# An encoder trunk on eight cores: the first FFN's first three chunks multiplied together, and the split ring's second half moved over query and key buffers

### What does this kernel compute?

```python
for layer in range(DEPTH):
    i = layer // 2
    if layer % 2 == 0:
        h = h + even_mixer(rmsnorm(h, ev_norm[i]), ...)
    else:
        h = h + odd_mixer(rmsnorm(h, od_norm[i]), ...)
    h = h + swiglu(rmsnorm(h, ffn_norm[layer]), ffn_w_gate[layer], ffn_w_up[layer], ffn_w_down[layer])
return rmsnorm(h, final_norm)

def swiglu(h, w_gate, w_up, w_down):
    return (jax.nn.silu(h @ w_gate) * (h @ w_up)) @ w_down
```

### What does the change do?

Three things change. First, the chunks `u0` 0, 1 and 2 are multiplied together: for each of the eight input tiles, as it arrives, its products with all three chunks, in three PSUM banks; chunks 2 and 3 use banks 6 and 7 instead of 2 and 3, and 2 and 3 are left to the residual. Second, the squares are no longer added up by GpSimd: TensorE sums each of their four parts with the matrix of ones between the chunks' tiles, into bank 5. Third, `wf_hi`/`wf_lo` and the prefetch area `w_early` swap places in SBUF, so that the ring's second half lies over the query and key buffers of the attention instead of its transposed scores; its first use waits for the last `B` projection and the last scores of kind A instead of the last attention output, and the first four chunks' splits move from slots `eo` 6, none, `eo` 7 and `u0` 0 to slots `eo` 3, 4, 5 and 6.

```diff
@@ -108,6 +108,7 @@
 HILO = 4
 RING = 4
 RING_FIRST = HILO // 2
+TOGETHER = 3
 WIDE = [c for c in SPLIT if c >= U0]
 WIDE_NO = {c: n for n, c in enumerate(WIDE)}
 
@@ -183,8 +184,8 @@
 
     before, n = raw_before(c), WIDE_NO[c]
     after = 0 if before is None else SLOT_OF[before] + 2
-    after = max(after, SLOT_OF[WIDE[n - RING]] + 2 if n >= RING else AT["u0", 0] - 3 + n)
-    return max(after, SLOT_OF[c] - 3)
+    after = max(after, SLOT_OF[WIDE[n - RING]] + 2 if n >= RING else AT["u0", 0] - 6 + n)
+    return max(after, SLOT_OF[c] - 3) if n >= RING else after
 
 
 SPLIT_AT = {}
@@ -296,12 +297,12 @@
         own_hid = sb("own_hid", [NQ, 2, S])
         fin_gain = o[:].rearrange("p k w -> p (k w)")[:, 0:S]
         xo = o[:].rearrange("p k w -> p (k w)")[:, S:2 * S].rearrange("p (k n) -> p k n", n=NQ)
-        w_early = sb("w_early", [P, CHUNKS_IN[EARLY] * 8 * P])
         second_ring = ExitStack()
         with second_ring:
             wf_hi = allocate(second_ring, "wf_hi", [P, RING - RING_FIRST, 8 * P], F32R)
             wf_lo = allocate(second_ring, "wf_lo", [P, RING - RING_FIRST, 8 * P], F32R)
         w_ring2 = sb("w_ring2", [P, CHUNKS_IN[RING2] * 8 * P])
+        w_early = sb("w_early", [P, CHUNKS_IN[EARLY] * 8 * P])
 
         ffn0 = ExitStack()
         with ffn0:
@@ -408,6 +409,10 @@
             if phase == "d0" and down_pair(i) is not None:
                 return [("od", down_pair(i), 4 + 2 * (down_pair(i) % 2))]
             return []
+
+        def feed_bank(i):
+
+            return i + 4 if i in (2, 3) else i % 8
 
         def parts(c):
 
@@ -523,9 +528,8 @@
                 pe.wait_ge(sq_summed, 3)
                 mm(ps[:, 3, :], ones, sq[:, 0, :], start=True, stop=True).then_inc(ss_done, 1)
 
-            def residual_norm(name):
-                n = ("f0", "od").index(name)
-                pe.wait_ge(acc_done, 3 * n + 3)
+            def residual_norm():
+                pe.wait_ge(acc_done, 3)
                 pe.wait_ge(o_act, 8)
                 pe.wait_ge(o_dve, 8)
                 for a in range(2):
@@ -663,6 +667,22 @@
                 w = raw(c)[:, 2 * j * n:2 * (j + 1) * n]
                 mm(ps[0:NQ, bank, 0:n], lhs, w[:, 0:n], start=first, stop=final)
                 return mm(ps[NQ:P, bank, 0:n], lhs, w[:, n:2 * n], start=first, stop=final)
+
+            def first_chunks(c):
+
+                pe.wait_ge(w_lo_ready, SPLIT_NO[c + TOGETHER - 1] + 1)
+                for k in range(KT):
+                    pe.wait_ge(xb_low, k + 1)
+                    for n in range(TOGETHER):
+                        last = pair_product(ps[:, feed_bank(n), :], tile(c + n, k), xb0[:, k, :, :], k == 0, k == KT - 1)
+                        if k == KT - 1:
+                            last.then_inc(chunk_used, 1)
+                    if k % 2 == 1:
+                        pe.wait_ge(sqb_done, k // 2 + 1)
+                        for a in range(2):
+                            last = mm(ps[:, 5, 0:W], ones, sq_b[:, k // 2, a * W:(a + 1) * W], start=(k == 1 and a == 0),
+                                      stop=(k == KT - 1 and a == 1))
+                last.then_inc(ss_done, 1)
 
             def use(phase, i):
 
@@ -738,14 +758,16 @@
                     q, part = divmod(i, 4)
                     if part == 0 and q >= 2:
                         pe.wait_ge(gate_sum, q - 1)
-                    if part == 2 and q >= 2:
-                        pe.wait_ge(up_done, q - 1)
-                    if i == 7:
+                    if part == 2 and q:
+                        pe.wait_ge(up_done, max(q - 1, 1))
+                    if i == 5:
                         pe.wait_ge(root_done, ROOT_AT["f0"])
+                    if i == 0:
+                        first_chunks(c)
+                    if i < TOGETHER:
+                        return
                     for k in range(KT):
-                        if i == 0:
-                            pe.wait_ge(xb_low, k + 1)
-                        last = pair_product(ps[:, i % 8, :], tile(c, k), xb0[:, k, :, :], k == 0, k == KT - 1)
+                        last = pair_product(ps[:, feed_bank(i), :], tile(c, k), xb0[:, k, :, :], k == 0, k == KT - 1)
                 elif phase == "d0":
                     for j in range(8):
                         m, k = divmod(8 * i + j, FT)
@@ -846,8 +868,8 @@
                     use(*SLOTS[s])
                 if SLOTS[s] == ("cq", 1):
                     first_norm()
-                if SLOTS[s] in (("u0", 1), ("c", 1)):
-                    residual_norm({"u0": "f0", "c": "od"}[SLOTS[s][0]])
+                if SLOTS[s] == ("c", 1):
+                    residual_norm()
                 if SLOTS[s] == ("u1", 3):
                     own_norm()
                 if SLOTS[s] == ("d1", 1):
@@ -871,8 +893,8 @@
                 if parts_free(c):
                     act.wait_ge(chunk_used, parts_free(c))
                 if c >= U0 and RING_FIRST <= WIDE_NO[c] < RING:
-                    act.wait_ge(o_act, 8)
-                    act.wait_ge(o_dve, 8)
+                    act.wait_ge(chunk_used, after_chunk("B", 15))
+                    act.wait_ge(score_done, 3 * RANK["A", 3] + 3)
                 copy(parts(c)[0], raw_to_split(c)).then_inc(w_hi_ready, 1)
 
             def root(dst, bank, n, name, width):
@@ -939,7 +961,7 @@
             def up_lows(q):
                 act.wait_ge(chunk_used, after_chunk("u0", 4 * q + 3))
                 act.wait_ge(gate_sum, q + 1)
-                b = 4 * (q % 2) + 2
+                b = feed_bank(4 * q + 2)
                 copy(by_low[:], ps[:, b:b + 2, W:2 * W]).then_inc(up_low_done, 1)
 
             def hidden_high(q):
@@ -1078,7 +1100,7 @@
                     swapped(1, W)
                 if phase == "u0" and i % 4 == 1:
                     if i == 1:
-                        root(rms_b[:], 7, W, "f0", DM)
+                        root(rms_b[:], 5, W, "f0", DM)
                     gate_lows(i // 4)
                 if ffn_pair(s, 2, 1) is not None:
                     gate_silu(ffn_pair(s, 2, 1))
@@ -1494,11 +1516,10 @@
 
             def residual(name, j):
 
-                n = ("f0", "od").index(name)
-                pool.wait_ge(sqb_done, 4 * n + j + 1)
+                pool.wait_ge(sqb_done, 4 + j + 1)
                 if j:
                     if j > 1:
-                        pool.wait_ge(acc_done, 3 * n + j - 1)
+                        pool.wait_ge(acc_done, j - 1)
                     tt(sq_b[:, 0, :], sq_b[:, 0, :], sq_b[:, j, :], add).then_inc(acc_done, 1)
 
             def own_scaled(j):
@@ -1556,7 +1577,7 @@
                 for name, j, bank in residual_groups(s):
                     if name == "od":
                         own_scaled(j)
-                    residual(name, j)
+                        residual(name, j)
                 if phase == "u0" and i in (22, 26, 30, 34):
                     pool.wait_ge(bias_landed, 16)
                     pool.wait_ge(cmask_landed, 16)
```

### Where does the old version spend its time?

The page is one execution under the profiler, slowest core; times in us unless marked ns, Lnnn a source line. Parts: engine busy times, 40 slices in busy tenths (PEclk is TensorE's granted clock), DMA queues, the critical chain, the costliest instruction groups (busy, mean ns, idle before and its releaser), DMA issues.

```text
span 471.7 us, 7339 instructions; the slowest of 8 cores (469.8 to 471.7 us)
## 1 busy us (share of the span) xinstructions
PE 437.4 (93%) x2750; PEld 349.0 (74%) x2750; DVE 272.2 (58%) x446; ACT 225.4 (48%) x401; POOL 69.6 (15%) x73
## 2 busy tenths in 40 slices
PE   1897999899999987999999999999989999899994
PEld 0575887576767887999999999999979894333531
DVE  1768635646545246799988886666566662311101
ACT  2632465474755236756766664565555542401201
POOL 1443101523334202050000000011100000000000
PEclk9997999999999997999999999999999999999998
DMA  7974312220105658999998788977599997999992
GB/s 190 336 216 131 91 47 73 86 71 2 44 14 211 211 193 248 334 335 338 315 365 254 212 249 248 316 242 222 212 294 327 345 321 226 321 336 348 320 323 74
DMA packets 33602, 106.61 MB, mean 226 GB/s; under 512 B 3936, under 2 KB 5728, under 8 KB 33568
## 3 DMA queue, kind: packets, MB, share of 16 engines
q1 hardware_dynamic: 32832, 104.85, 69.8%
q10 hardware_dynamic: 736, 1.31, 0.8%
HBM read 105.88 MB, written 0.26 MB: 225 GB/s over the span
## 4 chain that ended last, share of the span: by engine, by line
PE 79%; DVE 10%; ACT 4%; issue 3%; DMA 2%; POOL 1%; SPq 0%; ACTq 0%; DVEq 0%; POOLq 0%
PE ps L508 25%; PE ps L664 13%; PE ps L509 11%; DVE w_lo L1139 3%; PE ps L733 3%; PE ps L501 3%; PE ps L502 3%; PE ps L503 3%; PE ps L570 2%; PE ps L562 2%; DMA x_all<-in_xT 2%; PE ps L589 2%; PE ps L770 2%; PE ps L723 2%; PE ps L665 1%
## 5 line engine op out<-in xcount | busy, mean ns | idle before, releaser
L508 PE MATMUL ps<-xb,w_hi 128*128 128x368 f32 x240 | 72.5, 370 | 3.1 <-DVE xb L1243 3.1
L508 PE MATMUL ps<-xb,wf_hi 128*128 128x368 f32 x240 | 69.4, 361 | 0.5 <-DVE xb L1243 0.5
L509 PE MATMUL ps<-xb,w_lo 128*128 128x184 f32 x240 | 60.6, 253 | 0.0
L509 PE MATMUL ps<-xb,wf_lo 128*128 128x184 f32 x240 | 59.2, 247 | 0.0
L508 PEld LDWEIGHTS ps<-xb,w_hi 128*128 128x128 f32 x240 | 46.7, 194 | 4.3 <-DVE xb L1243 2.9
L1139 DVE TENSOR_TENSOR w_lo<-w_raw,w_hi 128x512 fp32r<-128x512 f32 (+2 forms) x37 | 37.1, 1009 | 19.7 <-ACT w_hi L866 19.6
L509 PEld LDWEIGHTS ps<-xb,w_lo 128*128 128x128 f32 x240 | 47.5, 198 | 0.0
L509 PEld LDWEIGHTS ps<-xb,wf_lo 128*128 128x128 f32 x240 | 45.9, 191 | 0.0
L508 PEld LDWEIGHTS ps<-xb,wf_hi 128*128 128x128 f32 x240 | 45.1, 188 | 0.7 <-DVE xb L1243 0.7
L866 ACT ACTIVATE w_hi<-w_raw 128x512 fp32r<-128x512 f32 (+2 forms) x37 | 27.1, 740 | 15.9 <-PE ps L503 7.5
L501 PE MATMUL ps<-xn_hi,w_hi 128*128 128x512 f32 (+1 forms) x48 | 21.7, 453 | 12.3 <-DVE xn_lo L1338 12.3
(11 more groups left out here) (267 smaller groups left out, 995.7 us busy)
## 6 DMA issues: line engine op xcount, KB each, us to landing
w_early<-in_w_u SPq DMA_DIRECT2D x36, 512.0 KB, 14.2
w_early<-in_w_d SPq DMA_DIRECT2D x24, 512.0 KB, 11.7
w_raw<-in_w_u SPq DMA_DIRECT2D x19, 512.0 KB, 10.3
w_early<-in_w_c SPq DMA_DIRECT2D x12, 512.0 KB, 7.3
w_raw<-in_w_d SPq DMA_DIRECT2D x11, 512.0 KB, 9.2
w_late<-in_w_u SPq DMA_DIRECT2D x10, 512.0 KB, 17.4
w_raw<-in_w_B SPq DMA_DIRECT2D x16, 256.0 KB, 2.7
w_raw<-in_w_eo SPq DMA_DIRECT2D x8, 512.0 KB, 5.0
```

The costliest lines, as they stand in the source:

```text
L508: mm(halves(dst[:, 0:2 * n], n), lhs[0], pair, start=first, stop=False, skip_group_check=True)
L509: return mm(dst[:, 0:n], lhs[1], pair[:, 0, :], start=False, stop=final, skip_group_check=True)
```

### How fast was the old version?

| what | value |
|---|---|
| time, median of 3 runs | 473.98 us (473.53 to 474.74) |
| profiled execution | 473.46 us, span 471.7 us on the slowest core |
| spans of the 8 cores | 469.8 to 471.7 us |
| busy | TensorE 93%, VectorE 58%, ScalarE 48%, GpSimd 15% |
| chain that ended last | TensorE 79%, VectorE 10%, ScalarE 4% |
| granted TensorE clock, mean of core 3 | 0.981 |

### Faster or slower?

New time over old: 1.0099, so slower.

The changed kernel is slower: 478.26 and 478.47 us against 473.0 to 474.74 us for the kernel before, a ratio of 1.0099 with a 95% interval of 1.007 to 1.0128, so about 4.7 us. (In some executions, three of the changed kernel's five among them at 493.91 to 495.64 us, the cores of a whole die are stretched; all times compared here are of executions without that, or of cores of dies without it.) The profiled execution took 478.26 us.

What follows compares the result with a forecast made beforehand. The prediction took TensorE to bound the kernel where the change acts. A gain of about 3 us, a stall of about 4 us and 2.5 us from half clock made it 3.5 us slower: 477.5 us, range 473.5 to 480.0.

Steps and rivals of the forecast that it cites:

- The stall: In the fifth output projection chunk, TensorE waits about 4 us for VectorE's output copy, at about 168 us, not 162.64.
- the landing of the second chunk: Before VectorE's output copy: the second chunk lands near 165 us, then its copy and subtraction take 1.0 and 1.2 us.
- The projection, said to work without a gap: At the end of the attention output projection, TensorE was said to work without a gap, a stage with no slack.
- The half clock: Rest of the output projection, after the TensorE wait: half clock for some 6 us, costing 2.5 us more.
- The gain: Start of first FFN: three chunks end near 185.5 us, not 190.5; of 5 us, 1.8 given back, about 3 remain.
- Where the gain comes from: Start of first FFN: multiplying three chunks by each arriving tile fills TensorE's gaps, where the clock had fallen to 0.53.
- The sum: Whole kernel: -3 + 4 + 2.5 = 3.5 us slower, 477.5 us.
- That all of it reaches the end: From the change to the kernel's end: the whole 3.5 us slowdown reaches the end, since TensorE stays the bound.

### Why was the prediction right, and where its steps were off?

The main cause of the slowdown is the new place of the first four weight splits (ScalarE's rounding copy and VectorE's subtraction). They stand ahead of the copies that deliver head pair 6 to the output projection, in engines that work in order, and the first of them waits for a weight chunk that lands only at 163.5 us on the slowest core. TensorE therefore stands still for 2.7 to 5.9 us in the fifth projection chunk, a stage with no slack, and its clock falls to half behind (or within) that gap. With the splits alone moved early and the old products kept, the kernel took 479.3 to 483.2 us against 474.2 to 475.9 us for the kernel before on the same chip (ratio 1.0123); with the new products kept and the splits two slots later, behind the copies, it took 474.68 us against 475.73 us, with that stall at nothing. Multiplying three chunks together is not what costs.

- *The stall.* The prediction put VectorE's output copy at about 168 us and the stall at about 4 us. Measured on the slowest core: copy at 168.11 us, stall 4.43 us. The size was right, the step to it was not quite: the prediction let the landing of the second chunk set the copy, but the second chunk had landed before its split's turn came. What sets it is the first chunk's landing: on every core the copy begins 4.6 us after the first split does, which is the work that stands between them. That the slowest core's stall came out as predicted is in part luck, as over the cores it ranged from 2.7 to 5.9 us with ScalarE's wait for that chunk (3.6 to 6.7 us). With the two chunks loaded far ahead, 2.1 us of stall were left on every core: the order of the work costs that by itself. The projection, said to work without a gap, has one more wait, 0.6 us for the last head pair's copy, in both kernels alike.
- *The half clock.* Predicted: some 6 us at half clock behind the stall, for 2.5 us. Measured: 0.51 from 168.2 to 173.4 us and 2.5 us on the slowest core; on the others 1.5 to 3.0 us. It was least, 1.5 to 1.8 us, on the four cores where the half clock lasted half as long, and on one where more than half of the stretch fell into the stall itself, where it costs nothing.
- *The gain.* Predicted about 3 us: 5 us won up to the end of the three chunks, and 1.8 us given back behind them, in front of the sixth chunk's split. Measured from the last output copy, in the mean of the cores: 5.3 us won, 2.4 us given back, by unrounded figures 2.8 us left up to the first addition of the down projection to the residual (120.7 us, not 123.5 us). The three chunks with their sums took 9.2 us at clock 1.00. TensorE's waits there are 0.9 us in front of the sixth chunk and, on some cores, 0.4 to 0.6 us soon after; about half of what is given back is not explained by waits and stays open.
- *Where the gain comes from* was a step that was wrong. The prediction credited it to multiplying together. With that alone (new products, splits as late as before) the stretch shrank by 1.7 us; the early splits add the other 1.1 us, since no split then stands ahead of the residual: the first FFN product follows the last output copy by 3.0 us, by 4.1 us with the splits late, and by 4.4 us in the kernel before. So two fifths of the gain come from the very move that brings the loss.
- *The sum.* Predicted 3.5 us slower, measured 4.7 us (478.3 against about 473.5 us). In the mean of the cores the sum held: 6.1 us lost, 2.8 us regained. But the time is that of the slowest core, and the loss differs by core: the four that stalled 4.4 to 5.9 us lost 6.9 to 8.0 us, where 6.5 us were predicted. The slowest core lost 6.9 us and, set against the slowest core of the kernel before, regained only 2.3 us.
- *That all of it reaches the end* held: from the first down-projection residual to the last product with the final gain the slowest core takes 170.1 us, as in the kernel before.

### What carries over to other kernels?

Work that is brought forward takes a place in an in-order engine's list: look at what stands behind it there and who waits for that, and bring it forward only past things that have slack. Here the first split's 5.3 us wait for its data was passed on to an exponential, an output copy and TensorE; two slots later the same work costs nothing. Give a gap on TensorE two prices: its length, and the stretch at half clock that can follow even a 2 us gap, as it did here on six cores of eight.

### What did the runs show of the hardware?

A gap of 2.1 us in otherwise unbroken work of TensorE was enough for the clock to fall on six of eight cores (0.61 in the mean of the 3.3 us behind it on the slowest) and not on the other two, at the same gap; it cost the six 1.6 to 1.7 us. The length of the gap alone does not tell: with the splits alone moved early, a gap of 3.1 us on one core left the clock at 1.00, while one of 2.7 us on another brought it to half. In the kernel with the splits late, gaps of 0.6 and 0.9 us at the end of the projection left the clock at 1.00 on all cores. VectorE's subtraction on 128x184, two inputs in SBUF, took 0.40 us by itself and 0.89 to 1.2 us beside an addition on GpSimd. One product of the square sums, 128x184 on a matrix of ones, is recorded as two passes of 319 to 346 ns.
